# The output projection as seven half-size products with sums of y, of the memory's values and of w_out

**Profile.** One profiled execution on the slowest core, in us unless ns is written; L12 is line 12 of the kernel. 1 busy time (PEld: TensorE's weight loads), 2 busy tenths in 40 slices (PEclk: granted clock), 3 DMA queues, 4 the chain that ended last, 5 costly groups with the idle time before them and its releaser, 6 DMA issues.

```text
span 2572.3 us, 34000 instructions
## 1 busy us (share of the span) xinstructions
PE 2519.1 (98%) x11834; PEld 2107.2 (82%) x11834; DVE 1546.5 (60%) x2234; ACT 1208.6 (47%) x1756; POOL 522.3 (20%) x462
## 2 busy tenths in 40 slices
PE   8999999999999999999999999999999999999998
PEld 7788887888788888888878888888887888888886
DVE  5567467655656636565656664656675565465567
ACT  5444344544454425455454443544455444354445
POOL 4154454000205510000201441000020254000002
PEclk9999999999999999999999999999999999999999
DMA  8521468435522132543542213355453222334445
GB/s 303 179 66 66 180 211 284 168 117 170 189 66 82 51 115 85 194 148 131 164 165 66 82 50 115 99 180 163 142 170 132 66 66 73 108 132 159 152 149 178
DMA packets 197311, 348.30 MB, mean 135 GB/s; under 512 B 7344, under 2 KB 120368, under 8 KB 188944
## 3 DMA queue, kind: packets, MB, share of 16 engines
q1 hardware_dynamic: 194208, 337.36, 39.4%
q10 hardware_dynamic: 2928, 8.66, 0.8%
HBM read 320.83 MB, written 25.17 MB: 135 GB/s over the span
## 4 chain that ended last, share of the span: by engine, by line
PE 85%; DVE 4%; issue 4%; POOL 2%; DMA 2%; ACT 2%; DVEq 0%; ACTq 0%; POOLq 0%; SPq 0%
PE banks L1661 25%; PE banks L1663 25%; PE banks L1662 25%; PE banks L1832 3%; PE banks L1812 1%; PE banks L1856 1%; PE banks L1871 1%; PE banks L1873 1%; POOL queries L747 1%; DVE w_lo L1192 1%; DMA raw<-w_mix 1%; POOL next_x L806 1%; DVE w_lo L1199 1%; DMA raw<-in_w_down 1%; PE banks L1885 1%
## 5 line engine op out<-in xcount | busy, mean ns | idle before, releaser
L1661 PE MATMUL banks<-h_hi,w_hi 128*128 128x512 f32 (+1 forms) x1728 | 668.1, 387 | 14.7 <-issue 4.5
L1663 PE MATMUL banks<-h_hi,w_lo 128*128 128x512 f32 (+1 forms) x1728 | 659.7, 382 | 0.0
L1662 PE MATMUL banks<-h_lo,w_hi 128*128 128x512 f32 (+1 forms) x1728 | 659.6, 382 | 0.0
L1192 DVE TENSOR_TENSOR w_lo<-raw,w_hi 128x2048 fp32r<-128x2048 f32 x144 | 350.2, 2432 | 289.3 <-ACT w_hi L820 289.0
L820 ACT ACTIVATE w_hi<-raw 128x2048 fp32r<-128x2048 f32 x144 | 275.6, 1914 | 259.5 <-PE banks L1661 217.3
L1661 PEld LDWEIGHTS banks<-h_hi,w_hi 128*128 128x128 f32 x1728 | 325.3, 188 | 81.0 <-issue 19.8
L1663 PEld LDWEIGHTS banks<-h_hi,w_lo 128*128 128x128 f32 x1728 | 325.1, 188 | 63.3
L1662 PEld LDWEIGHTS banks<-h_lo,w_hi 128*128 128x128 f32 x1728 | 325.5, 188 | 61.0
L1661 PE MATMUL banks<-w_hi,u_hi 128*128 128x512 f32 x896 | 350.4, 391 | 0.7 <-issue 0.7
L1663 PE MATMUL banks<-w_hi,u_lo 128*128 128x512 f32 x896 | 348.7, 389 | 0.0
L1662 PE MATMUL banks<-w_lo,u_hi 128*128 128x512 f32 x896 | 348.7, 389 | 0.0
(11 more groups left out here) (178 smaller groups left out, 3255.3 us busy)
## 6 DMA issues: line engine op xcount, KB each, us to landing
raw<-in_w_up SPq DMA_DIRECT2D x64, 1024.0 KB, 5.4
raw<-w_mix SPq DMA_DIRECT2D x64, 1024.0 KB, 4.8
raw<-in_gla_w_in SPq DMA_DIRECT2D x57, 1024.0 KB, 5.1
raw<-in_w_down SPq DMA_DIRECT2D x48, 1024.0 KB, 4.7
raw<-in_w_out SPq DMA_DIRECT2D x24, 1024.0 KB, 5.0
xin<-in_w_down SPq DMA_DIRECT2D x10, 1024.0 KB, 5.0
w_mix<-xin SPq DMA_DIRECT2D x10, 1024.0 KB, 9.7
xres<-in_x SPq DMA_DIRECT2D x4, 2048.0 KB, 7.7
```

Of the source, the lines that this page charges most:

```text
L1192: nc.vector.tensor_tensor(w_lo[:, i % 2, :], raw[:, i % 2, :], w_hi[:, i % 2, :].bitcast(F32), ALU.subtract).then_inc(lo_split.sem, PIECES)
L1661: after_chunk(pe.matmul(to, left[0], right[0], start=start, stop=False, skip_group_check=goes_on))
L1662: pe.matmul(to, left[0], right[1], start=False, stop=False, skip_group_check=goes_on)
L1663: return pe.matmul(to, left[1], right[0], start=False, stop=stop, skip_group_check=goes_on)
```

**Starting point.**

| | before |
|---|---|
| median of 3 runs | 2569.7 us (2567.25 to 2574.26) |
| the profiled execution's own time | 2574.08 us |
| its span in the profile | 2572.3 us |
| PE busy | 2519.1 us (98%), 11834 matmuls |
| DVE busy | 1546.5 us (60%) |
| ACT busy | 1208.6 us (47%) |
| POOL busy | 522.3 us (20%) |
| DMA | 348.30 MB, mean 135 GB/s |

**Reference program.**

```python
h = rms_norm(x, norm_mix[i])
m = rms_norm(mem, norm_mem[i])
y_mix, xq = gla_branch(h, gla_w_in[j], ...)          # (1, 2048, 1024), (1, 2048, 512)
y_mem = memory_cross_attention(xq, m, w_kv[i])       # (1, 2048, 512)
x = x + jnp.concatenate([y_mix, y_mem], axis=-1) @ w_out[i]     # w_out: (1536, 1024)
x = x + sq_relu_mlp(rms_norm(x, norm_mlp[i]), w_up[i], w_down[i])
return rms_norm(x, final_norm)
```

**Modification.** The projection's left operand [y | memory values] (512 tokens) and w_out are cut in quarters: tokens by halves (2 pairs of tiles), the contraction by halves (y's heads 0 and 1 with the first two memory heads; y's heads 2 and 3 with the last two), the columns by halves. Seven products M1 to M7 of 256 tokens by 768 by 512 columns replace eight: 7 x 2 x 6 x 3 = 252 matmuls with 512 columns in a block. Each has a part from y ("y", a full chunk of weights) and one from the memory ("m", half a chunk), in 12 chunks in place of 6.

- The four sums of w_out's quarters are made once by GpSimd, 6 more steps of `mix_sums`, stored in `w_out_mix`; 8 steps of all 22 are made ahead instead of 6 of 16, and 3 instead of 2 in the first block's output projection.
- The four sums of y (`y_sums`, 128x1024 each) and of the memory's values (`mem_sums`, 128x512 each) are made on VectorE in every block, their high parts on ScalarE and their low parts on VectorE. ScalarE copies the memory's values a second time for it. The low parts of y itself stay on GpSimd, 6 of them instead of 8.
- The products' contributions are added to `xres` on VectorE: 14 adds of 128x512 instead of 8.
- w_out's chunks are split in two pieces (of 128x1024) each.
- The order on TensorE around the last chunk of the attention changes, and with it the banks; the last product, M4, gives only the second pair of token tiles, so the norm of the first two tiles comes ahead of it.
- Some tensors are moved in SBUF to make room.

The diff, cut (the loads and stores of `w_out_mix`, the tensors and the signals are left out):

```diff
 C_XQ, C_Q, C_K, C_V, C_R = 0, 2, 4, 6, 10
 C_OUT = C_R + 4
-OUT_ORDER = (2, 0, 1)
-C_MLP = C_OUT + 6
+OUT_CHUNKS = [(("M1", "m"), ("M5", "m")), (("M1", "y"),), (("M2", "m"),), (("M2", "y"),), (("M5", "y"),),
...
             ("M4", A22, T4, 2, False, (1, 0))]
+OUT_BANKS = {"M1": 2, "M6": 2, "M7": 2, "M4": 2, "M5": 4, "M3": 4, "M2": 6}
...
+Y_PLACE = {S4: 0, S3: 1, S1: 2, S2: 3}
+MEM_PLACE = {S1: 0, S2: 1, S3: 2, S4: 3}
+Y_LOWS = [(0, 0), (1, 0), (0, 1), (1, 1), (2, 1), (3, 1)]
 MLP = []
...
-MIX_STEPS = UPS
+OUT_MIX = 6
+MIX_STEPS = OUT_MIX + UPS
+MIX_EARLY = 8
+MIX_IN_OUT = 11
...
                 yield use
-    for what, c in (("o", 3), ("kT", 3), ("oT", (0, 0)), ("oT", (1, 0)), ("oT", (2, 0)), ("oT", (3, 0)), ("su", 3),
-                    ("oT", (0, 1)), ("oT", (1, 1)), ("oT", (2, 1)), ("oT", (3, 1))):
-        for use in state_uses(what, c):
-            yield use
-    for d in range(2):
-        for t in range(TILES):
-            yield 2 + t, ("out", d, t)
+    def products(*names):
+        for name in names:
+            for pair in range(2):
+                yield OUT_BANKS[name] + pair, ("out", name, pair)
+    yield from products("M1")
+    yield from output_uses((0, 0), (1, 0))
+    yield from products("M5")
+    yield from state_uses("o", 3)
+    yield from output_uses((0, 1), (1, 1), (2, 0), (2, 1), (3, 0), (3, 1))
+    yield from state_uses("kT", 3)
+    yield from products("M2")
+    yield from state_uses("su", 3)
+    yield from products("M6", "M3", "M7", "M4")
     for g in range(KD // 2):
-        yield (6, 7, 2, 3)[g], ("hT", 0, g)
+        yield (6, 7, 4, 5)[g], ("hT", 0, g)
     for g in range(KD // 2):
-        yield 4 + g, ("hT", 1, g)
+        yield (2, 3, 6, 7)[g], ("hT", 1, g)
     for what in MLP:
...
                     for p in range(2):
                         act.wait_ge(*full(n, ("pv", t, p)))
+                        to = (mem_sum[:, MEM_PLACE[S3], :], mem_sum[:, MEM_PLACE[S4], :], mem_a21[:],
+                              mem_sum[:, MEM_PLACE[S1], :])[2 * (t // 2) + p]
+                        to = to.rearrange("p (k t) -> p k t", k=2)[:, :, (t % 2) * P:(t % 2 + 1) * P]
+                        nc.scalar.activation(to, heads_of(bank(("pv", t, p))[:, 0:2 * P], 2), ACT.Copy)
                         nc.scalar.activation(at_chunk(mem_hi[:, 2 * p:2 * p + 2, :], t),
                                              heads_of(bank(("pv", t, p))[:, 0:2 * P], 2), ACT.Copy)\
                             .then_inc(hi_part.sem, 1)
...
@@ -1055,20 +1216,31 @@
                         rung_decays(c, hs % 4 + 1)
                     if hs % 4 == 1 and c + 1 < TILES:
                         near_decays(c + 1)
+                    if hs in (12, 14):
+                        mem_sum_high((S1, S2)[hs // 2 - 6])
                 gate_tanh(KD - 1)
                 next_chunk(C_OUT)
+                for c, p in Y_LOWS[:2]:
+                    y_high(c, p)
                 o_square(TILES - 1)
+                for c, p in Y_LOWS[2:4]:
+                    y_high(c, p)
+                o_norm(TILES - 1)
+                next_chunk(C_OUT + 1)
+                mem_sum_high(S4)
+                mem_sum_high(S3)
                 keys_back(TILES - 1)
-                for c in range(TILES - 1):
-                    if c == 1:
-                        o_norm(TILES - 1)
-                    y_high(c, 0)
-                y_high(TILES - 1, 0)
-                next_chunk(C_OUT + 1)
-                for c in range(TILES):
-                    y_high(c, 1)
+                next_chunk(C_OUT + 2)
+                y_sum_high(S1)
+                y_sum_high(S2)
+                next_chunk(C_OUT + 3)
+                y_sum_high(S3)
+                y_sum_high(S4)
+                next_chunk(C_OUT + 4)
+                for c, p in Y_LOWS[4:]:
...
+                def mem_sums(step):
+                    s1, s2, s3, s4 = (mem_sum[:, MEM_PLACE[e], :] for e in (S1, S2, S3, S4))
+                    to, a, b, op, behind = [(s3, s3, mem_a21[:], ALU.subtract, None), (s2, s1, s3, ALU.subtract, 0),
+                                            (s1, s1, mem_a21[:], ALU.add, None), (s4, s4, s2, ALU.subtract, 1)][step]
+                    if behind is not None:
+                        dve.wait_ge(*mem_sum_step.at(n, behind))
+                    nc.vector.tensor_tensor(to, a, b, op).then_inc(mem_sum_step.sem, 1)
+                def y_sums(*which):
+                    a11, a21 = (rows[:].rearrange("p c x -> p (c x)") for rows in (scratch, y_rows))
+                    a12, a22 = (late_rows[:, 2 * t:2 * t + 2, :].rearrange("p c x -> p (c x)") for t in range(2))
+                    s1, s2, s3, s4 = (y_sum[:, Y_PLACE[e], :] for e in y_order)
+                    for e in which:
+                        to, a, b, op = {S1: (s1, a21, a22, ALU.add), S2: (s2, s1, a11, ALU.subtract),
+                                        S3: (s3, a11, a21, ALU.subtract), S4: (s4, a12, s2, ALU.subtract)}[e]
+                        if e == S1:
+                            for p in range(2):
+                                dve.wait_ge(*read(n, ("oT", TILES - 1, p)))
+                        elif e != S3:
+                            dve.wait_ge(*y_sum_ready.at(n, {S2: 0, S4: 1}[e]))
+                        nc.vector.tensor_tensor(to, a, b, op).then_inc(y_sum_ready.sem, 1)
+                def mem_sum_low(e):
+                    dve.wait_ge(*mem_sum_hi_ready.at(n, mem_order.index(e)))
+                    dve.wait_ge(*mem_sum_step.at(n, 3))
+                    nc.vector.tensor_tensor(mem_sum_lo[:, MEM_PLACE[e], :], mem_sum[:, MEM_PLACE[e], :],
+                                            mem_sum_hi[e].bitcast(F32), ALU.subtract)\
+                        .then_inc(mem_sum_lo_ready.sem, 1)
+                def y_sum_low(e):
+                    dve.wait_ge(*y_sum_hi_ready.at(n, y_order.index(e)))
+                    dve.wait_ge(*y_sum_ready.at(n, {S1: 1, S2: 3, S3: 2, S4: 3}[e]))
+                    nc.vector.tensor_tensor(y_sum_lo[:, Y_PLACE[e], :], y_sum[:, Y_PLACE[e], :],
+                                            y_sum_hi[e].bitcast(F32), ALU.subtract)\
+                        .then_inc(y_sum_lo_ready.sem, 1)
...
                         o_mean_square(hs // 2 - 5)
+                    for step in {8: (0, 1), 9: (2,), 11: (3,)}.get(hs, ()):
+                        mem_sums(step)
+                    if hs in (13, 15):
+                        mem_sum_low((S1, S2)[hs // 2 - 6])
                 take_rung(TILES - 1, RUNGS - 1)
                 silu(KD - 1)
                 next_chunk(C_OUT)
+                for c, p in Y_LOWS[:2]:
+                    gate_output(c, p)
                 o_mean_square(TILES - 1)
-                for c in range(TILES):
-                    gate_output(c, 0)
+                for c, p in Y_LOWS[2:4]:
+                    gate_output(c, p)
                 next_chunk(C_OUT + 1)
+                for c in (2, 3):
+                    for p in range(2):
+                        gate_output(c, p)
+                y_sums(S1, S2)
+                next_chunk(C_OUT + 2)
                 update_state(TILES - 1)
-                for c in range(TILES):
-                    gate_output(c, 1)
+                y_sums(S3, S4)
+                y_sum_low(S1)
...
+                def add_product(name, pairs=(0, 1)):
+                    row, col = OPERANDS_OF[name][2]
+                    for pair in pairs:
+                        if name in ORDERED:
+                            dve.wait_ge(*read(n, ("out", ORDERED[name], pair)))
+                        add_out(("out", name, pair), 2 * row + pair, slice(512 * col, 512 * (col + 1)))
+                next_chunk(C_OUT + 3)
+                y_sum_low(S2)
+                dve.wait_ge(*xres_loaded.at(n, 0))
+                add_product("M1")
+                mem_sum_low(S4)
+                mem_sum_low(S3)
+                next_chunk(C_OUT + 4)
+                add_product("M2")
+                y_sum_low(S3)
+                next_chunk(C_OUT + 5)
+                add_product("M5")
+                y_sum_low(S4)
+                next_chunk(C_OUT + 6)
+                add_product("M6")
+                next_chunk(C_OUT + 7)
+                next_chunk(C_OUT + 8)
+                add_product("M7")
+                next_chunk(C_OUT + 9)
+                split_lo_piece(n, C_OUT + 11, 0)
+                add_product("M3")
+                split_lo_piece(n, C_OUT + 11, 1)
+                for t in range(2):
+                    norm_ms(0, t)
+                for t in range(2):
+                    norm_scale(0, t, xres, hn)
+                next_chunk(C_OUT + 11)
+                add_product("M4", (0,))
+                norm_ms(0, 2)
                 h_low(0, 0)
+                add_product("M4", (1,))
+                norm_scale(0, 2, xres, hn)
                 h_low(0, 1)
...
+                def out_part(i, piece, pairs=(0, 1)):
+                    name, part, k0 = out_piece_of(i, piece)
```

(160 more changed lines are left out.)

185 lines of the change are left out of this document (123 added, 62 removed).

**Predicted.** TensorE was taken to bound the output projection: 144 fewer matmuls save 31.3 us, against 4.7 us a block, 19 us, of net waits on a nearly full VectorE. Predicted 2557 us, range 2544 to 2571.

**Effect.** The kernel now needs 1.3% more time.

The kernel after takes 2605.76 us (median of 4 runs, 2603.88 to 2607.12), before 2570.68 us (2567.25 to 2574.26): a ratio of 1.0132, 95% interval 1.0119 to 1.0144. It is 35 us slower. The profiled executions differ by less, 2602.1 - 2572.3 = 29.8 us of span, because that of before (2574.08 us) was about as slow as the slowest of its first three runs and that of after was the fastest of its four.

What follows compares the result with a forecast made beforehand.

Steps and rivals of the forecast that it cites:

- the first block's larger share of GpSimd sums: First block: the larger share of sums made on GpSimd was taken as nearly free, with no us given.
- The saving of 31.3 us: Output projection on TensorE: 36 of 288 matmuls fewer per block, 144 x 0.217 us, all on the path setting the end.
- VectorE as the new wait: Projection: VectorE, given 29 us more in a some 58 us stage, becomes nearly full; net 4.7 us a block, 19 us.
- M6's memory part: Projection: TensorE was to wait 1.5 us for VectorE's queue before the memory part of product M6, in each block.
- the last chunk's transposes: Last attention chunk: about 1.5 us of wait a block for its norm, which less work now covers.
- M5's y part: Projection: TensorE was to wait 2 us for VectorE's queue before the y part of product M5, in each block.
- M6's y part: Projection: TensorE was to wait 1.3 us for VectorE's queue before the y part of product M6, in each block.
- The projection alone: Output projection over all four blocks: 31.3 us saved on TensorE, against 19 us of added waits.
- The strongest way to the other side: VectorE's in-order queue delays weights at nearly every product, memory sums delay attention's rungs: 9 us a block, ending at 2575 us.
- A slower kernel: Whole kernel: the outcome of being slower by over 0.3%, given a chance of 0.08.

**Why the prediction was wrong.**

The prediction was 2557 us and faster; the kernel became 35 us slower. The step that failed was the sentence that took "the first block's larger share of GpSimd sums" as nearly free. It put them at nothing without a reason, and looked at no row of the queue that issues their loads and stores and also loads the weights.

- **Main cause: the six steps that make w_out's sums, through SyncE's in-order queue.** They raise the late steps, those made during the first block's projection and MLP, from 10 to 14. Twelve of the late loads, in place of six, were placed right behind the store out of the same slot, and a store took a median of 11.0 us to land (9.7 before). The queue stood 118.3 us behind such stores between 290 and 520 us, against 48.8 us before, and the weights went out late: in the first block's MLP TensorE was idle for 29.4 us instead of 8.3, and its 1571 matmuls took 7.5 us longer, at a mean granted clock of 0.97. With the six steps left out and the seven products kept, the kernel took 2568.75 us, 0.9993 of before. With all the steps kept but the loads moved away from the stores, the steps spread over more of the block and the next block's x loaded later, it took 2579.67 us (1.0031), and the queue's wait for the steps' stores fell to 1.6 us. So the steps cost 36 us, and 26 of them lay in how they were placed. Which part of the placing gave how much was not measured, and what the remaining 10 us are stays open.
- **Their traffic is not the main cause.** Six copies of 1 MB in device memory that nobody waits for, added to the kernel without the six steps, cost 2.8 us by the medians, and the kernel with the steps spread moved the same bytes as the change and was 26 us faster.
- **The saving of 31.3 us** (36 matmuls of 0.217 us in each of four blocks) was there, and somewhat larger: 11834 matmuls became 11690. The 0.217 us came from 46 matmuls counted in 10 us, but two of these only reach into the stretch. In the kernel before 44 begin between 940 and 950 us, 0.227 us apart, as the two rows here show. That makes 8.2 us a block, 32.7 us in all. In blocks 2 to 4 the projection went from 76.0 to 72.3 us, so 3.7 of the 8.2 us stayed.

```profile
944.50 0.39 PE L1662 MATMUL banks<-w_lo,mem_hi 128*128 128x512 f32 x1
944.72 0.39 PE L1663 MATMUL banks<-w_hi,mem_lo 128*128 128x512 f32 x1
```

- **VectorE as the new wait** was right, and near the size forecast, which was 4.7 us a block net. By the trace TensorE's waits in the second block, from the projection to the MLP's start, grew from 1.4 to 6.1 us. Of the 8.2 us the projection gave back 4.5 in each of blocks 2 to 4, and the MLP behind it, where the norm's tail now ends, another 1.0 (+3.2 us in three). VectorE was busy 24.73 of 25 us in the middle of the projection. The places agree only in part. Ahead of M6's memory part (1.4 us, 1.5 forecast) and of the last chunk's transposes (1.7, forecast 1.5 for its norm) they do; M5's y part waited 0.3 instead of 2 and M6's y part 0.5 instead of 1.3, while h_lo, for which no growth was forecast, went from 0.7 to 1.7. That the sum came so near is in part luck.
- **The projection alone** would by blocks 2 to 4 give 4 x 2.7 = 11 us (3.7 less the 1.0 behind it), near the 12 forecast. Without w_out's sums the measured gain was 0.0007 of 2572, 2 us, with an interval that reaches no gain. In its profiled execution, the fastest of ten, the first block's projection took 81.4 us against 76.1 before: a step's load behind its store also hit the half chunk of M4 there, TensorE waited 4.8 us for it, and the mean granted clock over that stage was 0.96.
- **The strongest way to the other side** that I named, 9 us a block of VectorE waits with the attention's rungs delayed too, did not happen: the first block's rungs took 123.7 us before and after. A slower kernel was given 8 in 100, and the one way to it that was named was not the one.

The extra 3.0 us ahead of the first block's rungs have the same mark: between 20 and 145 us the queue stood 45.0 us behind stores, in five waits, against 28.6 us in three before. They went away with the six steps left out and only six made ahead (80.0 us, against 83.4 and 80.4 before); the two more steps ahead were not tried by themselves.

**What to carry to other kernels.**

Here a one-time piece of work that shares a queue with the weights cost more by where it waited than by its bytes (26 of 36 us lay in the placing). So before adding such steps, read what that queue waits for now. Here 48.8 us stood behind stores already, a warning that the busy times of whole engines (SyncE is not among them) cannot give. Put a load that needs a store's end at least one store's landing time behind it, with other work between; moving the steps to another engine's queue is another way, which no run tried. And count the slots: a step here is a load (4.9 us), four sums (4 x 1.27) and a store (11.0), 21 us, so by this estimate two slots take one step every 10.5 us at best. The 14 late steps then want 147 us of a stage, where the 10 of before want 105. In the change their stores went out over 172 us, from 314.7 to 486.4, one every 13.2 us.

**What the runs showed of the hardware.**

After an idle stretch of 5.6 us TensorE ran at 1.2 GHz (granted clock 0.50) for 5.7 us: matmuls with 512 columns began 0.43 us apart, then 0.23 again. So a wait costs more than its length: in the first block's MLP 21.1 us of added idle came with 7.5 us of added busy time for the same matmuls. With the steps spread the mean clock there was 1.00.

The steps' stores, 1 MB each from SBUF to device memory, took a median of 11.0 us to land in the change, 9.7 us before and 8.6 us with the steps spread. Their loads of the same size took 4.9 us in the change and before; with the steps spread they took 9.7 us. The layout in memory differs between load and store, so no run puts this down to the direction alone.

VectorE's subtraction of 128x1024 took 2.25 us at 332.08, where its mean in the second block's projection was 1.22 us, while GpSimd's subtraction of 128x512 was running:

```profile
331.99 1.26 POOL L840 TENSOR_TENSOR xin<-xin 128x512 f32<-128x512 f32 x1
```

GpSimd's took 2.36 us at 315.34, where VectorE was splitting weights, and 1.27 us alone:

```profile
315.34 2.36 POOL L835 TENSOR_TENSOR xin<-xin 128x512 f32<-128x512 f32 x1
```

The Trainium skill, "SBUF — State Buffer", section "SBUF: two separate sides", says that an instruction of VectorE with two SBUF inputs and one of GpSimd that reads SBUF take a shared pair of ports in turn, each for the whole instruction. The rows agree: 2.25 us is about 1.2 plus most of GpSimd's 1.26. At 332.08 it counted, for TensorE stood idle until VectorE's split was done; what it costs over the whole kernel no run shows.
